# Three norms between blocks: statistic, root, scaled output and squares moved to PSUM, high parts first, query reads by tile

### What does this kernel compute?

```python
y = hybrid_mixer(h, ...)
x = x + rms_norm(y, norm_mix_post[l])                  # place 1
h = rms_norm(x, norm_mem_pre[l])
...
y = memory_cross_attention(h, mem_n, ...)
x = x + rms_norm(y, norm_mem_post[l])                  # place 2
h = rms_norm(x, norm_mlp_pre[l])
y = squared_relu_mlp(h, w_up[l], w_down[l])
x = x + rms_norm(y, norm_mlp_post[l])                  # place 3; the second block then begins
...
def rms_norm(x, g):
    y = x * rsqrt(mean(x * x, axis=-1) + EPS)
    return y * g
```

### What was edited?

At the three places:

- The sum of squares of Y takes seven tiles; the eighth tile's square is added by a second ONES product into the same bank.
- The root of that statistic stays in bank 7, and Y times the root goes to a PSUM bank (POST_T). The last MLP output tile also stays in PSUM.
- The squares of the new X go to two PSUM banks in turn (POST_SQ), and VectorE adds each to SUM as it comes, where before it added them in SBUF, the first four in one step.
- In the quad that follows, tile 0 first takes the eight products with AH and then the four with AL.
- Fourteen products of HH tiles, whose result is not used, stand between the statistic and the quad.
- At place 1 the quad's statistic product stands six products before its end, and the scores wait for the query tiles one by one (1, 2, 4 of them), not for all four. At place 2 the banks of the first MLP chunk are numbered anew (UPM).

```diff
...
 UP0 = [2, 3, 4, 5, 0, 1, 2, 3]
+UPM = [0, 1, 2, 3, 4, 5, 0, 1]
+POST_T = {"m2": 4, "m3": 4, "b": 6}
+POST_SQ = {"m2": (5, 6), "m3": (5, 6), "b": (4, 5)}
+WARM = 14
 UP1 = [6, 0, 1, 2, 3, 4, 5, 6]
...
         SUM = TMP[:, 6, :]
-        RBP = TMP[:, 7, :]
...
-            def quad(n, banks, h, l, done, ready=None, free=None):
+            def quad(n, banks, h, l, done, ready=None, free=None, high=None, last_k=None):
...
                         pe.wait_ge(sem(f"raw_split{u}"), nth(f"raw_split{u}", n // 4 + 1))
+                    if high and k == 0:
+                        high(0)
+                        for j in range(4):
+                            mm(banks[j][:], WH[:, 0, j, :], h(0), start=True, stop=False)
+                            mm(banks[j][:], WL[:, 0, j, :], h(0), start=False, stop=False)
+                        ready(0)
+                        for j in range(4):
+                            mm(banks[j][:], WH[:, 0, j, :], l(0), start=False, stop=False)
+                        continue
                     if ready:
...
                     for j in range(4):
+                        if last_k and k == KT - 1 and j == 2:
+                            last_k()
                         if free and k == 0:
...
-                pe.wait_ge(sem(f"{p}_sum"), nth(f"{p}_sum", 6))
+                pe.wait_ge(sem(f"{p}_sum"), nth(f"{p}_sum", 7 if p in POST_T else 6))
                 mm(B[bank][:], ONES[:], SUM, start=True, stop=True).then_inc(sem(f"{p}_stat"), 1)
...
             def post_stat(p):
-                pe.wait_ge(sem(f"{p}_ysum"), nth(f"{p}_ysum", 8))
-                mm(B[7][:], ONES[:], SUM, start=True, stop=True).then_inc(sem(f"{p}_ystat"), 1)
-            def attention(p, scores, values, o_place):
+                pe.wait_ge(sem(f"{p}_ysum"), nth(f"{p}_ysum", 7))
+                mm(B[7][:], ONES[:], SUM, start=True, stop=False)
+                pe.wait_ge(sem(f"{p}_ysq"), nth(f"{p}_ysq", 8))
+                mm(B[7][:], ONES[:], TMP[:, 5, :], start=False, stop=True).then_inc(sem(f"{p}_ystat"), 1)
+            def keep_warm(bank):
+                for _ in range(WARM):
+                    mm(bank[:], HH[:, 4, 0:P], HH[:, 5, :], start=True, stop=True)
+            def attention(p, scores, values, o_place, ready=None):
                 a = ATT[p]
...
                             pe.wait_ge(sem(f"{p}_exp"), nth(f"{p}_exp", subs * (i - rot + 1)))
+                        if ready:
+                            ready(i)
                         for s in range(subs):
...
             post_stat("o1")
-            quad_then_units("mq", 4, a_high, a_low, tiles_ready("m2_al"), None)
-            stat("m2")
-            pe.wait_ge(sem("m2_q_read"), nth("m2_q_read", 4))
+            pe.wait_ge(sem("o1_yg"), nth("o1_yg", 1))
+            keep_warm(B[3])
+            quad(U0["mq"], B[0:4], a_high, a_low, "mq_quad", tiles_ready("m2_al"), None, tiles_ready("m2_ah"), lambda: stat("m2"))
+            def q_ready(i):
+                if i < 3:
+                    pe.wait_ge(sem("m2_q_read"), nth("m2_q_read", (1, 2, 4)[i]))
             attention("mem", lambda st, s, bank: mm(bank[:, 0:NMEM], Q[:, st[0], st[1] * P:(st[1] + 1) * P],
...
                       lambda h, kb: MV[:, kb, h * P:(h + 1) * P],
-                      lambda h, qt, bank: bank[:, qt * P:(qt + 1) * P])
+                      lambda h, qt, bank: bank[:, qt * P:(qt + 1) * P], q_ready)
...
             post_stat("o2")
+            pe.wait_ge(sem("o2_yg"), nth("o2_yg", 5))
+            keep_warm(B[0])
...
                         quad(U0[name], [B[b] for b in up[0:4]], a_high, a_low, f"{p}_quad", tiles_ready(f"{p}_al"),
-                             bank_read if before else None)
+                             bank_read if before else None, tiles_ready(f"{p}_ah") if p == "m3" else None)
                         stat(p)
...
-            mlp("m3", "mlp")
+            mlp("m3", "mlp", up=UPM)
             post_stat("m3")
-            quad(U0["bq"], B[0:4], a_high, a_low, "bq_quad", tiles_ready("b_al"))
+            pe.wait_ge(sem("m3_relu"), nth("m3_relu", 32))
+            keep_warm(B[0])
+            quad(U0["bq"], B[0:4], a_high, a_low, "bq_quad", tiles_ready("b_al"), None, tiles_ready("b_ah"))
             stat("b", cols=True)
...
+            def normed_post(p, gain, x_ready):
+                for t in range(KT):
+                    x_ready(t)
+                    nc.scalar.activation(AH[:, t, :], X[:, t, :], ACT.Copy, scale=vec(gain, t)).then_inc(sem(f"{p}_ah"), 1)
+                    if t >= 3:
+                        act.wait_ge(sem(f"{p}_sum"), nth(f"{p}_sum", t - 2))
+                    nc.scalar.activation(B[POST_SQ[p][t % 2]][:] if t else SUM, X[:, t, :], ACT.Square).then_inc(sem(f"{p}_xsq"), 1)
             def x_tiles(name):
...
                     nc.scalar.activation(Y[:, t, :], bank(t)[:], ACT.Copy, scale=vec(gain, t)).then_inc(sem(f"{p}_yg"), 1)
-                rsqrt(RBP, B[7][:], D, p + "y", (f"{p}_ystat", 1))
+                rsqrt(B[7][:], B[7][:], D, p + "y", (f"{p}_ystat", 1))
...
                   else act.wait_ge(sem("unit_done"), nth("unit_done", U0["out"] + t + 1)), lambda t: B[OUT_BANKS[t]])
-            normed("m2", "mem_pre", x_tiles("o1_x"))
+            normed_post("m2", "mem_pre", x_tiles("o1_x"))
             rsqrt(RB[:], B[7][:], D, "m2", ("m2_stat", 1))
...
                   else act.wait_ge(sem("mo_half"), nth("mo_half", t // 2 + 1)), lambda t: B[t % 4])
-            normed("m3", "mlp_pre", x_tiles("o2_x"))
+            normed_post("m3", "mlp_pre", x_tiles("o2_x"))
...
                             act.wait_ge(sem(f"{p}_ysum"), nth(f"{p}_ysum", t - 1))
-                        nc.scalar.activation(TMP[:, 4 + t % 2, :], Y[:, t, :], ACT.Square).then_inc(sem(f"{p}_ysq"), 1)
+                        y = Y[:, t, :] if t < KT - 1 else B[5][:]
+                        nc.scalar.activation(TMP[:, 4 + t % 2, :], y, ACT.Square).then_inc(sem(f"{p}_ysq"), 1)
                         act.wait_ge(sem(f"{p}_ysq"), nth(f"{p}_ysq", t + 1))
-                        nc.scalar.activation(Y[:, t, :], Y[:, t, :], ACT.Copy, scale=vec(post, t)).then_inc(sem(f"{p}_yg"), 1)
-                    rsqrt(RBP, B[7][:], D, p + "y", (f"{p}_ystat", 1))
-            mlp("m3", "mlp", "mlp_post")
-            normed("b", "mix2_0", x_tiles("m3_x"))
+                        nc.scalar.activation(Y[:, t, :], y, ACT.Copy, scale=vec(post, t)).then_inc(sem(f"{p}_yg"), 1)
+                    rsqrt(B[7][:], B[7][:], D, p + "y", (f"{p}_ystat", 1))
+            mlp("m3", "mlp", "mlp_post", UPM)
+            normed_post("b", "mix2_0", x_tiles("m3_x"))
             rsqrt(RB[:], B[7][:], D, "b", ("b_stat", 1))
...
-                for t in range(KT):
+                for t in range(KT - 1):
                     dve.wait_ge(sem(f"{p}_ysq"), nth(f"{p}_ysq", t + 1))
...
-            def x_update(p, q, gain, last=True):
+            def x_update(p, q, gain):
+                o = B[POST_T[q]][:]
+                def scaled(t):
+                    return done(v.tensor_tensor(o, Y[:, t, :], B[7][:], ALU.mult).then_inc(sem("dve_step"), 1), "dve_step")
+                def add_square(t):
+                    dve.wait_ge(sem(f"{q}_xsq"), nth(f"{q}_xsq", t + 1))
+                    own(v.tensor_tensor(SUM, SUM, B[POST_SQ[q][t % 2]][:], ALU.add).then_inc(sem(f"{q}_sum"), 1), f"{q}_sum")
                 dve.wait_ge(sem(f"{p}y_rb"), nth(f"{p}y_rb", 1))
+                n = scaled(0)
                 for t in range(KT):
-                    n = done(v.tensor_tensor(TMP[:, t % 2, :], Y[:, t, :], RBP, ALU.mult).then_inc(sem("dve_step"), 1), "dve_step")
                     dve.wait_ge(sem("dve_step"), nth("dve_step", n))
-                    done(v.tensor_tensor(X[:, t, :], X[:, t, :], TMP[:, t % 2, :], ALU.add).then_inc(sem(f"{p}_x"), 1), f"{p}_x")
-                    if t:
-                        low(q, t - 1, gain)
-                        square_sum(q, t - 1)
-                low(q, KT - 1, gain)
-                square_sum(q, KT - 1)
+                    done(v.tensor_tensor(X[:, t, :], X[:, t, :], o, ALU.add).then_inc(sem(f"{p}_x"), 1), f"{p}_x")
+                    if t >= 2:
+                        add_square(t - 1)
+                    if t < KT - 1:
+                        dve.wait_ge(sem(f"{p}_x"), nth(f"{p}_x", t + 1))
+                        n = scaled(t + 1)
+                    low(q, t, gain)
+                add_square(KT - 1)
...
                 for j in range(KT - 2 if tail else KT):
+                    if post and j == KT - 1:
+                        add_square(p, j - 1)
                     dve.wait_ge(sem("unit_done"), nth("unit_done", U0[name] + 16 * i + 8 + j + 1))
+                    if post and j == KT - 1:
+                        o = B[4 + j % 2][:]
+                        v.tensor_tensor(o, Y[:, j, :], o, ALU.add).then_inc(sem(f"{p}_yread"), 1)
+                        dve.wait_ge(sem(f"{p}_yread"), nth(f"{p}_yread", 8 * i + j + 1))
```

(10 more changed lines are left out.)

### Where does the old version spend its time?

The page is one execution under the profiler, slowest core; times in us unless marked ns, Lnnn a source line. Parts: engine busy times, 40 slices in busy tenths (PEclk is TensorE's granted clock), DMA queues, the critical chain, the costliest instruction groups (busy, mean ns, idle before and its releaser), DMA issues.

```text
span 1879.5 us, 22492 instructions
## 1 busy us (share of the span) xinstructions
PE 1794.0 (95%) x8320; PEld 1454.5 (77%) x8320; DVE 1091.6 (58%) x1217; ACT 441.7 (23%) x885; POOL 1064.1 (57%) x588
## 2 busy tenths in 40 slices
PE   7997888899999997999999999999999999999998
PEld 5885566678888885776888888887788888888886
DVE  7999737581625378236653434486776573525177
ACT  3213633430101023035220110111335320102021
POOL 7562363366666674532666666665255466666662
PEclk9998998899999998999999999999999999999999
DMA  6231131123333332311232333323122223333331
GB/s 219 79 101 46 46 90 45 46 78 101 96 95 100 90 100 67 106 53 44 90 100 91 101 93 97 101 90 89 35 68 79 76 93 101 90 101 95 95 101 45
DMA packets 46205, 161.32 MB, mean 86 GB/s; under 512 B 5152, under 2 KB 7712, under 8 KB 46000
## 3 DMA queue, kind: packets, MB, share of 16 engines
q1 hardware_dynamic: 44800, 157.31, 27.5%
q10 hardware_dynamic: 1328, 2.92, 0.5%
HBM read 158.11 MB, written 2.10 MB: 85 GB/s over the span
## 4 chain that ended last, share of the span: by engine, by line
PE 82%; DVE 14%; issue 2%; ACT 2%; DMA 0%; DVEq 0%; SPq 0%; ACTq 0%
PE bank L343 19%; PE bank L345 19%; PE bank L344 19%; DVE bank L1608 4%; PE bank L378 2%; PE bank L379 2%; PE bank L380 2%; DVE AL L1511 2%; PE bank L947 1%; PE bank L917 1%; PE bank L919 1%; PE bank L918 1%; DVE TMP L1790 1%; PE bank L962 1%; PE bank L964 1%
## 5 line engine op out<-in xcount | busy, mean ns | idle before, releaser
L274 POOL TENSOR_TENSOR WL<-RAW,WH 128x1024 fp32r<-128x1024 f32 x292 | 745.5, 2553 | 24.4
L269 POOL TENSOR_SCALAR WH<-RAW 128x1024 fp32r<-128x1024 f32 x292 | 319.0, 1093 | 762.1 <-PE bank L345 381.2
L343 PE MATMUL bank<-AH,WH 128*128 128x512 f32 x848 | 331.5, 391 | 0.0
L345 PE MATMUL bank<-AH,WL 128*128 128x512 f32 x848 | 330.0, 389 | 0.0
L344 PE MATMUL bank<-AL,WH 128*128 128x512 f32 x848 | 330.0, 389 | 0.0
L343 PE MATMUL bank<-HH,WH 128*128 128x512 f32 x832 | 325.2, 391 | 0.0
L344 PE MATMUL bank<-HL,WH 128*128 128x512 f32 x832 | 323.8, 389 | 0.0
L345 PE MATMUL bank<-HH,WL 128*128 128x512 f32 x832 | 323.7, 389 | 0.0
L1847 DVE TENSOR_TENSOR HL<-TMP,HH 128x512 fp32r<-128x512 f32 x96 | 242.3, 2524 | 4.0 <-ACT HH L1281 0.8
L1276 ACT ACTIVATE TMP<-bank 128x512 f32<-128x512 f32 x96 | 57.3, 596 | 778.9 <-PE bank L345 738.9
L1853 DVE TENSOR_TENSOR Y<-Y,bank 128x512 f32<-128x512 f32 x72 | 49.5, 688 | 309.1 <-PE bank L345 309.1
(11 more groups left out here) (355 smaller groups left out, 2413.3 us busy)
## 6 DMA issues: line engine op xcount, KB each, us to landing
RAW<-wstream SPq DMA_DIRECT2D x292, 512.0 KB, 3.5
X<-xT SPq DMA_DIRECT2D x4, 512.0 KB, 7.5
out<-Y SPq DMA_DIRECT2D x8, 256.0 KB, 2.2
TMP<-memT ACTq DMA_DIRECT2D x1, 1024.0 KB, 8.5
MIX<-bands ACTq DMA_DIRECT2D x1, 768.0 KB, 7.1
BF<-masks ACTq DMA_DIRECT2D x1, 352.0 KB, 3.7
MIX<-pool_w ACTq DMA_DIRECT2D x1, 256.0 KB, 2.8
GM<-gla_masks ACTq DMA_DIRECT2D x1, 128.0 KB, 4.2
```

The source lines that it names most:

```text
L269: nc.gpsimd.tensor_scalar(WH[:, s, :, :].rearrange("p k n -> p (k n)"), RAW[:, s, :], 1.0, 1.0, ALU.mult, ALU.mult).then_inc(sem("w_high"), 1)
L274: nc.gpsimd.tensor_tensor(WL[:, s, :, :].rearrange("p k n -> p (k n)"), RAW[:, s, :], f32(WH[:, s, :, :].rearrange("p k n -> p (k n)")), A ...
L343: mm(bank, WH[:, slot, k, :], h(k), start=(k == 0), stop=False)
L345: last = mm(bank, WL[:, slot, k, :], h(k), start=False, stop=(k == KT - 1))
```

### What were the times without the change?

| what | value |
|---|---|
| median of 3 runs | 1880.14 us (1878.17 to 1883.28) |
| profiled execution, its own time | 1881.33 us |
| span of its profile | 1879.5 us |
| TensorE (PE) busy | 1794.0 us, 95% |
| VectorE (DVE), GpSimd (POOL), ScalarE (ACT) busy | 58%, 57%, 23% |
| place 1, 275 to 284 us | PE busy 3.96 of 9.00, granted clock 0.55 |
| place 2, 362 to 371 us | PE busy 3.96 of 9.00, granted clock 0.50 |
| place 3, 731 to 740 us | PE busy 4.20 of 9.00, granted clock 0.50 |
| first scaling of Y to the quad's statistic product, places 1, 2, 3 | 32.0, 31.6, 31.6 us |

### What was predicted before the run?

The prediction took TensorE, 1794 of 1879.5 us busy, to bound the kernel. Savings of 7.4, 3.8 and 6.6 us at the three places, 17.8 us in all, led to 1862 us, range 1853 to 1872.

### Faster or slower?

New time over old: 0.9892, so faster.

The changed kernel took 1860.64 us in the median (1860.44 to 1861.06, four runs), the kernel before on the same chip 1879.99 us (1878.17 to 1883.28): a ratio of 0.9892, 95% interval 0.9877 to 0.9908. Its profile has a span of 1859.0 us against 1879.5.

The account below looks back on a forecast made before the run.

Parts of the forecast that it names:

- TensorE, idle or slow at three places, bounds the kernel: Whole kernel: TensorE, 1794 of 1879.5 us busy, sets the time; its idle or slow time at the three places counts.
- The terms of the sum: Savings by place, first to third, all on TensorE's path: 7.4 + 3.8 + 6.6 = 17.8 us.
- The last square off VectorE and the held add moved ahead: 4, 1.1 and 1.1 us: Before the quads: both changes bring an earlier start, about 4 us at the third place, about 1.1 at the other two.
- VectorE paces TensorE in the quad; 28.5 us in place of 31.6 from the scaling on: Inside the quad: only low parts can still be held; scaling to quad's end takes 28.5 us instead of 31.6.
- One query read before the scores, and the statistic six products sooner: 1.3 and 1.4 us: First place: statistic six products sooner saves 1.4 us; scores waiting for one query read, not four, about 1.3 more.
- The 14 products fit into the gap and keep the clock up: Before each quad: 14 products fit into roughly 3.5 us of root, scaling and AH and keep the clock up.
- High parts first, 1.3 us per place: Start of each quad: taking high parts first saves about 1.3 us per place.
- The way to the other side: All places: 14 products at half clock, low parts held in every GpSimd subtraction, gain eaten: 1882 us; chance of slower 0.03.

### Why was the prediction right, and where its reasons were not?

The main cause of the gain is that three of VectorE's four operations per tile now have an operand in PSUM, and GpSimd's weight splits no longer hold them up. With the scaled output, the squares and the root put back into SBUF, and nothing else altered, the kernel took 1872.7 us against 1860.6 with them in PSUM and 1879 to 1880 before: 12.1 of the 19.4 us. In the traces the rest is the shorter way from the last output product to the first scaling, 7.0 us over the three places, and the earlier scores behind place 1, 1.6 us.

- **TensorE, idle or slow at three places, bounds the kernel.** Right. The traces are 20.4 us shorter at the three places and in the scores behind the first; 17.8 us were forecast. The unchanged stretches before and behind them differ by about 1.5 us, one each way.
- **The terms of the sum.** As they are stated, they do not give the forecast's 7.4, 3.8 and 6.6 us by place. They give 6.9, 4.2 and 7.1 us, 18.2 in all, and that only if the 1.3 us for high parts first lie within the 28.5 us of the quad. The traces show 7.9, 5.0 and 7.5 us.
- **The last square off VectorE and the held add moved ahead: 4, 1.1 and 1.1 us.** Right: 4.15 us at the third place, 1.22 and 1.64 at the others. With that part alone undone, the statistic of Y made as before, the three stretches grew by 4.07, 1.83 and 1.13 us, and the kernel took 1865.4 us in the median, in runs from 1861.6 to 1868.1; its interval just overlaps that of the changed kernel.
- **VectorE paces TensorE in the quad; 28.5 us in place of 31.6 from the scaling on.** Right in size: 28.1 us at the second and third place, and at the first 26.8 to a statistic that stands 1.4 us before the quad's end. Right in cause too for the changed kernel, where TensorE waits for two held low parts in each quad: an add with both inputs in SBUF took up to 2.89 us, the same add with one input in PSUM at most 0.68. The Trainium skill (SBUF — State Buffer, section "Who interferes with whom") says that a VectorE instruction with two SBUF inputs contends with a GpSimd instruction that reads SBUF, and that one with at most one SBUF input, outside some faster modes, does not; these traces agree, with those numbers. It also says that the order of issue decides which of the two waits; here the subtraction takes 2.36 us where it came first or together, and 2.72 where a low part was still running. But that the estimate met 28.1 us was luck in part: how often the low parts are held was not worked out. With six more unused products, and at the first place with the statistic of Y made as before, the holds came to 0.8 to 1.0 us and not 4.4. TensorE then ran the quad without a break, in 24.8 us from the scaling (23.0 to 23.4 to the early statistic of the first place).
- **One query read before the scores, and the statistic six products sooner: 1.3 and 1.4 us.** Right in size: with those six products the first place's quad is as long as the other two, 28.1 us, and the stretch from the query reads on is 1.6 us shorter. No run undid these two alone.
- **The 14 products fit into the gap and keep the clock up.** They do: the granted clock is 1.00 over the three starts, where it was 0.50 to 0.55. But this is the step that failed as a reason for a gain. With the products added to the kernel before, the clock over the quad rose from 0.84 to 0.86 to 0.94, and the time was 1877.4 us, a ratio of 0.9991 with 1 in its interval; VectorE was held longer in that run, so it does not show the clock alone. With them taken out of the changed kernel, the clock at the starts fell to 0.66 to 0.83, and the kernel took 1852.4 us in the median (1850.9 to 1860.2): not slower. There TensorE ran the quads without a break, and the slow start cost 1.5 to 3.0 us in each, less than the 4.0 us that the two waits cost with the 14 products. So the clock is worth something; in these traces the products bought it at a higher price. They bring TensorE's use of the first weights, and with it GpSimd's next subtraction, forward, from 11.2 to 12.3 us after the scaling to 9.5. That is the moment at which VectorE starts a low part, the only kind of operation left that can be held. Twenty products moved the subtraction 0.4 us on, past that start, and the time fell to 1850.7 us with more work on TensorE.
- **High parts first, 1.3 us per place.** The first product did come 1.2 us sooner after the scaling, but in the run with 20 products it came 0.7 us later than with 14 and the quad ended 3.4 us sooner. With 14, the two waits that follow set the quad's end. No run undid this part alone, and no gain is shown for it.
- **The way to the other side** (the 14 products at half clock, every low part held) was half seen: two of eight low parts were held at each place, for 2.2 us each, which kept the gain at 19 us where 29 were within reach by a constant.

So the total came out because the shorter lead-ins and the operations moved out of SBUF were priced about right, while the holds that remained, and which the clock's products helped to cause, were not worked out. They are a matter of a tenth of a microsecond: with the statistic of Y made as before, the same code was held for 4.4 us in two of its quads and for 0.8 in the third.

### What carries over to other kernels?

Where VectorE stands on the critical path and GpSimd works beside it, give each VectorE operation at most one SBUF input; here that was worth 12 us without any change in the number of operations. Before adding work that keeps TensorE's clock up, ask what TensorE waits for once it runs: an earlier start can move a third engine's work into a worse moment and cost more than the clock gives, here 4.0 us in a quad against 1.5 to 3.0. When two engines can hold each other, try a few shifts of the phase; here six unused products more changed the time by ten microseconds.

### What was not expected of the hardware?

Adding 18 matrix products to a kernel that TensorE bounds made it 10.0 us faster. Removing 42 made it 8.3 us faster in the median, though one of the four runs, at 1860.2 us, was level with it. GpSimd's first step, a copy with a single input, also holds a VectorE operation with two SBUF inputs: with the scaled output back in SBUF, an add took 1.53 us, not 0.68. Between subtraction and low part, less than 0.1 us in the start decides which of them waits. With the statistic of Y made as before, at the first place, a low part that started at 286.06 us, 0.06 ahead of the subtraction, took 0.75 us and the subtraction 2.95; at the second, one that started at 361.84, 0.01 behind it, took 2.90 and the subtraction 2.37.
